# State space history of a hybrid decoder step: its inputs and token tables put in place during the attention's last tiles, two token tiles per product

## The chip, the cores and the metric

The program runs on the 8 cores of one Trainium2 chip. Each core runs the same instructions on its own data, and no core talks to another. The metric is the device time in microseconds (us) of the slowest core for one execution; smaller is better.

## The reference

One layer of a decoder trunk with three parallel groups of heads: an RG-LRU, an S5 state space with complex diagonal state, and a dilated sliding-window attention. It is evaluated for a prompt of 4,096 tokens and for 8 short samples. The part that the change touches is the state space of the prompt:

```
# u: input of the group (tokens, 16 groups of 16 channels); state: 16 groups x 64 complex numbers
dt = exp(log_dt)
a  = exp((lam_re + i lam_im) dt)                  # one complex factor per state number
bu = u @ (coef * b)                               # each token's input to the state
x[t] = a x[t-1] + bu[t]                           # scan over all tokens
y[t] = Re(x[t] @ c) + d u[t]
y    = gelu(y); y = y * sigmoid(y @ glu_w + glu_b); y = y * silu(gb)
```

Before the output projection the three groups are normalised and joined.

## The kernel before, in words

Each core owns 512 of the 4,096 prompt tokens (OWN) and one sample. It projects x for all tokens up to its own end, so that no core waits for another: the 3,584 tokens ahead of its own (HIST, 28 tiles of 128, HT = 28) are its history. Four stages follow each other with a barrier of all engines between them: `project` (the products with the input weights), `attend` (12 attention tiles), `ssm` with `ssm_gate` (state space and the sample's attention) and `project_out`. Nothing is planned by a scheduler: in each stage every engine has a list of instructions written out by hand, with semaphores between them. SyncE (SP) issues all DMAs, so its list is the order of the DMA queue.

The state space takes the history only as the state ahead of the core's own tokens. It is worked out by tiles. `table` (16 groups of 128x128) holds, for a token's place in a tile of 128, the powers of a by which it counts at the tile's end. It is built from two small factors (`down_c` for the 8 tokens of a chunk, `down_b` for 16 chunks) by two products and a sum of 128x2048 on VectorE (`powers`, L2005 to L2008), then transposed on TensorE in four stages (`turn_table`, L1823) with a copy out by ScalarE (`copy_stage`, L1961). Per pair of groups (HPAIRS = 8 pairs) TensorE multiplies the table by all 28 tiles of u (`history`, L1847: two products with 448 = 28 x 16 columns, fp32). VectorE weighs the result by each tile's own power of a (`tile_re`, `tile_im`; L2022 and L2023, 2 x 28 x 16 = 896 elements each) and sums over the tiles (L2025, 1,792 elements a partition). u of the history comes from HBM in four loads into `uh` (L1746), which `project` wrote to `u_all`, token by token (L642). TensorE and VectorE each have their 8 pairs strung between other work: transposes of the state's weights (`turn_weights`, L1818), transposes of the own tokens' u (`turn_u`, L1829), products by distance (`by_distance`, L1835), and the sample's attention (`sample.scores` L2333, `sample.turn` L2347, `sample.values` L2363). GpSimd meanwhile masks the sample's q (L2319), works out the phases `cs` (L1772), the imaginary half of `rr` (`out_of_state`, L1719 to L1722; the real half is VectorE's), a memset of `u_dm`, and after the DMAs L1751 the `rate` (L1803). `into_state` (L1858) waits for the last pair to be read (`hist_read`), and the scan over the own chunks is L2079.

In `attend`, tile u is scored in visit u and weighed in visit u + 2 (LAG). SP's list per visit: the load of V for tile u, after the weighing of tile u - 2 (`load_v`, L1373 to L1378); at tiles 3, 5, 7 and 9 half of the sample's cached K or V (L1460); the store of tile u - 2 (L1466), which is four DMAs for the wide tiles 8 to 11. GpSimd gathers K for tiles 4 to 11 (L1486, L1488), the wide ones in three copies each. VectorE adds the bias and takes the minimum from PSUM (L1601), ScalarE takes the exponential (L1629), TensorE transposes (L1530) and weighs (L1546, L1549).

Of the kernel before, what the change touches and what calls it, by code (L numbers as in the profile page):

```python
# [18 lines left out]
ALU = mybir.AluOpType  # L19
ACT = mybir.ActivationFunctionType  # L20
# [369 lines left out]
def project(nc, t, keep, early):  # L390
    with ExitStack() as ctx:
# [214 lines left out]
        def _(sp):  # L606
# [23 lines left out]
            def store_z(v):  # L630
# [11 lines left out]
                sp.dma_start(t["u_all"][v * P:v * P + n, :], first).then_inc(z_stored[s], 16)  # L642
# [724 lines left out]

def load_v(sp, t, early, tile):
# [43 lines left out]
def attend(nc, t, keep, late, early):  # L1412


    with ExitStack() as ctx:
# [7 lines left out]
        pT = f.sb("pT", [P, HEADS, 2, P])  # L1423
        o, o_stored = late["o"], late["o_stored"]
# [5 lines left out]
        weighed = early["weighed"]  # L1430
# [15 lines left out]
        def _(sp):  # L1446
# [23 lines left out]
        def _(pool):  # L1470
# [5 lines left out]
            for tile in TILES:  # L1476
                if tile.level == 0:
                    continue
                s = tile.u % SLOTS
                if tile.u >= len(TILES) // 3 + SLOTS:  # L1480
                    pool.wait_ge(s_done, HEADS * (tile.u - SLOTS + 1))
# [7 lines left out]
                last.then_inc(k_copied, 1)  # L1489

# [149 lines left out]
STAGE_LHS, STAGE_TABLE, STAGE_U, STAGE_LAG = 0, 8, 12, 16  # L1640
STAGES = 20
FOUR = 4
HPAIRS = GROUPS // 2


def ssm(nc, t, keep, late):
    with ExitStack() as ctx:
# [3 lines left out]
        wv = late["wv"]  # L1651
        rr = f.sb("s_rr", [P, 2, GROUPS, CH + 1, GC])
        turn_i = f.sb("s_turn", [P, P])
        pick = f.sb("s_pick", [P, 3, P])
        uh = f.sb("s_uh", [P, HT, D_SSM])

        chunked = f.sb("s_chunked", [P, 2 * 2 * HT * GC + 2 * GROUPS * GC])
        ug = chunked[0:CHUNKS, 0:CH * D_SSM].rearrange("p (c e) -> p c e", c=CH)
        gb = ug
        prod = chunked[:, 0:4 * HT * GC]  # L1660
        U = chunked[:, 4 * HT * GC:]
# [6 lines left out]
        table_h = f.sb("s_table_h", [P, 2 * GROUPS * CHUNKS])  # L1668
        table = table_h[:, 0:GROUPS * P].rearrange("p (g n) -> p g n", g=GROUPS)
        h = table_h.rearrange("p (x g k) -> p x g k", x=2, g=GROUPS)  # L1670

        lags_z = f.sb("s_lags_z", [P, 2 * GROUPS * CHUNKS])
        AT_LAGS = 32
        lags = lags_z[AT_LAGS:AT_LAGS + GC, 0:GROUPS * P]
# [24 lines left out]
        loaded, ug_loaded, uh_loaded, dm_loaded = (f.sem(f"s_{n}") for n in ("loaded", "ug_loaded", "uh_loaded", "dm_loaded"))  # L1699
# [3 lines left out]
        table_step, rr_re, rr_im, gathered = f.sem("s_table"), f.sem("s_rr_re"), f.sem("s_rr_im"), f.sem("s_gathered")  # L1703
# [1244 lines left out]
```

## Time and profile before

| | us |
|---|---|
| median of 3 runs | 903.68 |
| the runs | 919.25, 903.68, 901.57 |
| the profiled execution's own time | 899.84 |
| its span, slowest core (core 2) | 898.1 |
| spans of the 8 cores | 891.7 to 898.1 |
| TensorE busy | 788.0 (88% of the span) |
| VectorE, ScalarE, GpSimd busy | 542.5, 454.7, 268.1 |

The span goes from the first to the last instruction of a core. The profile page gives the busy time of each engine, the chain of waits that ended last, and the costliest groups of instructions. The trace answers questions on one line, one tile or one stretch. PE is TensorE, PEld its loads of weights (beside its products), DVE is VectorE, ACT ScalarE, POOL GpSimd, SP SyncE; SPq marks the DMAs that SP issues. L1847 is line 1847 of the kernel before.

### The profile page before, as it was taken

What the parts mean: (1) busy time and instruction counts of PE and PEld (TensorE: products, weight loads), DVE (VectorE), ACT (ScalarE), POOL (GpSimd) and SP (SyncE); (2) the same over time, 40 slices, a digit from 0 to 9 for tenths busy, and PEclk for the clock granted to TensorE, in tenths of its full rate; (3) what the DMA queues carried; (4) which work ended last, traced back from release to release, by engine and by line L of the source; (5) the groups of instructions that cost most, each with busy time, mean ns of one, the idle gap of its engine ahead of it and who ended that gap; (6) DMA issues with size and microseconds to landing.
All of it is one profiled execution on the core that took longest, in us unless ns stands there. A gap on an engine that the chain in (4) does not pass through costs nothing. (4 is left out here: it accounts for less than half of the span.)

```text
span 898.1 us, 13522 instructions; the slowest of 8 cores (891.7 to 898.1 us)
## 1 busy us (share of the span) xinstructions
PE 788.0 (88%) x4989; PEld 648.0 (72%) x4989; DVE 542.5 (60%) x1079; ACT 454.7 (51%) x881; POOL 268.1 (30%) x444
## 2 busy tenths in 40 slices
PE   4589999999999999999999999948997398794897
PEld 4579988888888888888887587716874263673683
DVE  4257887564655745746737661366653689757854
ACT  5688888374473463562544642537652311066431
POOL 0222223700388888810000000038430952000300
PEclk9889999999999999999999999978988699796899
DMA  8546543312313304313062320057784701802232
GB/s 258 152 136 182 192 166 106 109 63 85 126 50 107 127 19 138 103 39 104 1 188 90 103 63 30 16 159 223 220 274 111 201 1 27 241 7 54 87 90 115
DMA packets 53454, 102.49 MB, mean 114 GB/s; under 512 B 10618, under 2 KB 39506, under 8 KB 50554
## 3 DMA queue, kind: packets, MB, share of 16 engines
q1 hardware_dynamic: 53388, 101.63, 36.8%
q8 instruction: 39, 0.64, 0.3%
q14 instruction: 27, 0.22, 0.1%
HBM read 81.39 MB, written 19.62 MB: 112 GB/s over the span
## 5 line engine op out<-in xcount | busy, mean ns | idle before, releaser
L781 PE MATMUL tok_ps<-w_hi,x_hi 128*128 128x512 f32 (+2 forms) x512 | 201.4, 393 | 9.2 <-DMA qk_gain<-in_qk_gain 6.9
L782 PE MATMUL tok_ps<-w_lo,x_hi 128*128 128x512 f32 (+2 forms) x512 | 195.1, 381 | 0.0
L783 PE MATMUL tok_ps<-w_hi,x_lo 128*128 128x512 f32 (+2 forms) x512 | 194.2, 379 | 0.0
L758 PE MATMUL ch_ps<-x_hi,w_hi 128*128 128x256 f32 (+1 forms) x432 | 130.8, 303 | 13.9 <-DVE w_lo L1031 11.4
L759 PE MATMUL ch_ps<-x_lo,w_hi 128*128 128x256 f32 (+1 forms) x432 | 123.6, 286 | 0.0
L760 PE MATMUL ch_ps<-x_hi,w_lo 128*128 128x256 f32 (+1 forms) x432 | 123.4, 286 | 0.0
L781 PEld LDWEIGHTS tok_ps<-w_hi,x_hi 128*128 128x128 f32 (+1 forms) x512 | 96.4, 188 | 30.8 <-issue 7.7
L931 ACT ACTIVATE z<-tok_ps,rs 128x1024 f32<-128x1024 f32 (+2 forms) x38 | 33.9, 908 | 159.1 <-PE tok_ps L783 126.0
L783 PEld LDWEIGHTS tok_ps<-w_hi,x_lo 128*128 128x128 f32 (+1 forms) x512 | 96.3, 188 | 21.9 <-issue 0.6
L782 PEld LDWEIGHTS tok_ps<-w_lo,x_hi 128*128 128x128 f32 (+1 forms) x512 | 96.7, 189 | 20.9 <-issue 0.6
L1079 DVE SCALAR_TENSOR_TENSOR xc<-yaT_xa,few,xc 128x256 f32<-128x256 f32 x144 | 81.1, 567 | 31.3 <-ACT xc L900 27.9
L758 PEld LDWEIGHTS ch_ps<-x_hi,w_hi 128*128 128x128 f32 x432 | 83.7, 194 | 15.6 <-DVE x_lo L1191 9.3
L759 PEld LDWEIGHTS ch_ps<-x_lo,w_hi 128*128 128x128 f32 x432 | 84.0, 194 | 0.8
L760 PEld LDWEIGHTS ch_ps<-x_hi,w_lo 128*128 128x128 f32 x432 | 83.5, 193 | 0.0
L1356 POOL TENSOR_TENSOR s_wv<-s_x,s_un 128x2048 f32<-128x2048 f32 x2 | 7.3, 3670 | 208.1 <-PE tok_ps L783 208.0
L768 PE MATMUL turns_ps<-xc,w_gates 128*128 128x256 f32 x192 | 51.6, 392 | 13.1 <-ACT qT_gates L908 11.5
L598 POOL TENSOR_TENSOR x_lo<-x_raw,x_hi 128x2048 fp32r<-128x2048 f32 x6 | 27.5, 4590 | 111.3 <-ACT x_hi L875 111.3
L1166 DVE COPY kT_stage<-turns_ps 128x384 f32<-128x384 f32 (+1 forms) x21 | 11.3, 537 | 69.1 <-PE turns_ps L807 69.0
L1072 DVE TENSOR_TENSOR yaT_xa<-ch_ps,rs_row 128x256 f32<-128x256 f32 x48 | 19.7, 419 | 52.1 <-PE ch_ps L760 52.1
L768 PEld LDWEIGHTS turns_ps<-xc,w_gates 128*128 128x128 f32 x192 | 33.3, 191 | 18.1 <-issue 12.9
L1629 ACT ACTIVATE p<-p,o 128x256 f32<-128x256 f32 (+1 forms) x72 | 33.7, 469 | 20.9 <-DVE o L1601 20.9
L907 ACT ACTIVATE qT_gates<-turns_ps,few 128x256 f32<-128x256 f32 (+1 forms) x51 | 23.2, 455 | 31.5 <-PE turns_ps L768 31.4
(374 smaller groups left out, 1613.6 us busy)
## 6 DMA issues: line engine op xcount, KB each, us to landing
x_tok<-in_x_tok SPq DMA_DIRECT2D x32, 512.0 KB, 5.3
x_raw<-in_xT SPq DMA_DIRECT2D x15, 1024.0 KB, 7.0
w_ring<-in_w_hist SPq DMA_DIRECT2D x11, 384.0 KB, 5.6
mid_u_all<-z SPq DMA_DIRECT2D x32, 128.0 KB, 2.1
s_cache<-in_w_out SPq DMA_DIRECT2D x8, 512.0 KB, 10.2
mid_v_all<-z SPq DMA_DIRECT2D x20, 192.0 KB, 2.2
mid_kT_all<-kT_stage SPq DMA_DIRECT2D x20, 192.0 KB, 2.8
v_tiles<-mid_v_all SPq DMA_DIRECT2D x20, 192.0 KB, 5.3
```

Source lines behind the costliest of these rows:

```text
L598: nc.gpsimd.tensor_tensor(lo(b), x_raw[:], hi(b).bitcast(F32), ALU.subtract).then_inc(split_pool, 1)
L758: pe.matmul(out, w_hi[:, k, cols], xh[:, k, 0:n], start=(k == 0), stop=False)
L759: pe.matmul(out, w_hi[:, k, cols], xl[:, k, 0:n], start=False, stop=False)
L760: last = pe.matmul(out, w_lo[:, k, cols], xh[:, k, 0:n], start=False, stop=(k == KT - 1))
L768: last = pe.matmul(gate_ps[:, m, 0:width(b)], wg[:, m, c], conv_out(b, c), start=True, stop=True)
L781: pe.matmul(out, xh, w_hi[:, k, c0:c1], start=(k == 0), stop=False)
L782: pe.matmul(out, xh, w_lo[:, k, c0:c1], start=False, stop=False)
L783: last = pe.matmul(out, xl, w_hi[:, k, c0:c1], start=False, stop=(k == KT - 1))
L907: act.activation(r[:, c, 0:n], gate_ps[:, 0, 0:n], ACT.Tanh, scale=0.5, bias=vec[:, 1, c:c + 1]).then_inc(r_out, 1)
L931: act.activation(z[0:n, s, 0:cols], tok_ps[0:n, v % 2].rearrange("p g n -> p (g n)")[:, 0:cols], ACT.Copy, scale=rs[0:n, rs_col(v):rs_col( ...
L1079: op = v.scalar_tensor_tensor(conv_out(b, c), conv_in(b, c, k), cw[:, c, k:k + 1], conv_out(b, c), ALU.mult, ALU.add)
L1629: act.activation(rows, rows, ACT.Exp, scale=-1.0, bias=o[:, s, D_ATT + h:D_ATT + h + 1], accum_out=o[:, s, D_ATT + HEADS + h:D_ATT + HEADS ...
```

## The change

- `project` stores u of the history's 28 tiles to a new tensor `u_hist` of shape [128, 28, 256] (the token's place in its tile first), so that a partition's 28 rows lie behind each other; `u_all` keeps only the own tokens and the sample's.
- `history_places` puts `uh`, the constants `turn` and `pick`, `table_h` and `lags_z` over places that the attention's K and bias held. SP loads `uh` in four quarters during the attention: two ahead of V of tile 10 (after the last K copy), one behind it, and one behind V of tile 11. The loads of the ssm stage are gone, and that of `ug` comes first there.
- GpSimd builds two tables in the attention: six operations of 128x256 ahead of its K copy of tile 9 (`table_of_tile_before`: `down_w`, which is `down_b` times the power of one tile), and behind its last K copy three operations of 128x2048 (table of the tile) and twelve of 128x512 (table of the tile before), in `history_tables`. VectorE's three table operations of the ssm stage are gone.
- A product takes two token tiles: `table_far` with the even tiles, then `table` with the odd ones, into the same PSUM columns (224 = 14 x 16 each). VectorE's multiplies take 448 elements and its sum 896, with the weight of the odd tile.
- In the ssm stage both tables are transposed first (8 transposes per batch, four batches, copied out by ScalarE and VectorE one half each), the pairs are strung anew, the weights' stages come behind the third pair, VectorE's half of `rr` comes behind the second pair, and `lags` moves to another place. ScalarE's square of ya and GpSimd's `rate` wait for other semaphores.

```diff
-                sp.dma_start(t["u_all"][v * P:v * P + n, :], first).then_inc(z_stored[s], 16)
+                u_out = t["u_hist"][:, v] if v < HT else t["u_all"][v * P - HIST:v * P - HIST + n, :]
+                sp.dma_start(u_out, first).then_inc(z_stored[s], 16)
...
+def table_of_tile_before(nc, pool, keep, down_w, shift, shifted):
...
+    for n, (out, a, b, op) in enumerate(steps):
+        if n:
+            pool.wait_ge(shifted, n)
+        nc.gpsimd.tensor_tensor(out, a, b, op).then_inc(shifted, 1)
...
+def history_tables(nc, pool, keep, hist, down_w, tabled):
...
+    tt(near, part(down_c[:, 0], "c", every), part(down_b[:, 0], "b", every), ALU.mult)
+    tt(far, part(down_c[:, 1], "c", every), part(down_b[:, 1], "b", every), ALU.mult)
+    tt(near, near, far, ALU.add)
+    for g in range(0, GROUPS, n):
+        gs = slice(g, g + n)
+        tt(far[:, gs], part(down_c[:, 0], "c", gs), part(down_w[:, 0], "b", gs), ALU.mult)
+        tt(temp, part(down_c[:, 1], "c", gs), part(down_w[:, 1], "b", gs), ALU.mult)
+        tt(far[:, gs], far[:, gs], temp, ALU.add)
...
+def load_history(sp, t, hist, a, b):
+
+    n = HT // 4
+    for m in range(a * n, b * n, n):
+        sp.dma_start(hist["uh"][:, m:m + n], t["u_hist"][:, m:m + n]).then_inc(hist["uh_loaded"], 16)
...
             def visit(tile, back):
+                if tile is not None and tile.u == len(TILES) - 2:
+                    sp.wait_ge(k_copied, len(TILES) - len(TILES) // 3)
+                    load_history(sp, t, hist, 0, 2)
                 if tile is not None and tile.u >= SLOTS:
                     sp.wait_ge(pv_done, tile.u - SLOTS + 1)
                     load_v(sp, t, early, tile)
+                if tile is not None and tile.u == len(TILES) - 2:
+                    load_history(sp, t, hist, 2, 3)
+                if tile is not None and tile.u == len(TILES) - 1:
+                    load_history(sp, t, hist, 3, 4)
...
+                if tile.u == len(TILES) - 3:
+                    table_of_tile_before(nc, pool, keep, down_w, shift, shifted)
                 if tile.u >= len(TILES) // 3 + SLOTS:
                     pool.wait_ge(s_done, HEADS * (tile.u - SLOTS + 1))
...
+            pool.wait_ge(scored, HEADS * (2 * len(TILES) // 3))
+            pool.wait_ge(k_copied, len(TILES) - len(TILES) // 3)
+            pool.wait_ge(shifted, 6)
+            history_tables(nc, pool, keep, hist, down_w, tabled)
...
+            sp.dma_start(ug, t["u_all"].rearrange("(k c) e -> k c e", c=CH)).then_inc(ug_loaded, 16)
             sample.loads(sp)
...
-            rows = t["u_all"][0:HIST, :].rearrange("(m p) e -> p m e", p=P)
-            for m in range(0, HT, HT // 4):
-                sp.dma_start(uh[:, m:m + HT // 4], rows[:, m:m + HT // 4]).then_inc(uh_loaded, 16)
...
-            pool.wait_ge(dm_loaded, 16 * CH)
+            pool.wait_ge(hist_done, HPAIRS)
             nc.gpsimd.tensor_copy(rate, column(mag[:, CH], CHUNKS)).then_inc(rated, 1)
...
+            def turn_tables(b):
+                if b:
+                    pe.wait_ge(near_out, b)
+                    pe.wait_ge(far_out, b)
+                for x, (of, done) in enumerate(((table, near_done), (table_far, far_done))):
+                    for n in range(FOUR):
+                        last = pe.transpose(stage_ps[:, x, n * P:(n + 1) * P], of[:, b * FOUR + n], keep["ident"][:])
+                    last.then_inc(done, 1)
...
-                    last = pe.matmul(pair_ps[p % 2][:, n, 0:HT * GC], table[:, g], uh[:, :, g * GC:(g + 1) * GC], start=True, stop=True)
+                    out, u = pair_ps[p % 2][:, n, 0:HM * GC], uh[:, :, g * GC:(g + 1) * GC].rearrange("p (m x) e -> p x m e", x=2)
+                    pe.matmul(out, table_far[:, g], u[:, 0], start=True, stop=False)
+                    last = pe.matmul(out, table[:, g], u[:, 1], start=False, stop=True)
...
-            for k in range(STAGE_LHS, STAGE_TABLE):
-                stage(k, turn_weights)
-            pe.wait_ge(table_step, 3)
-            for k in range(STAGE_TABLE, STAGE_U):
-                stage(k, turn_table)
-            pe.wait_ge(stage_out, STAGE_U)
-            pe.wait_ge(uh_loaded, 64)
-            history(0)
-            history(1)
-            sample.scores(pe, 0)
-            sample.scores(pe, 1)
+            turn_tables(0)
+            turn_tables(1)
+            pe.wait_ge(hist["uh_loaded"], 64)
+            history(0)
+            turn_tables(2)
+            history(1)
+            turn_tables(3)
+            sample.scores(pe, 0)
+            history(2)
+            sample.scores(pe, 1)
+            for k in range(STAGE_LHS, STAGE_LHS + 4):
+                stage(k, turn_weights)
+            history(3)
+            sample.scores(pe, 2)
+            for k in range(STAGE_LHS + 4, STAGE_U):
+                stage(k, turn_weights)
+            history(4)
             pe.wait_ge(gathered, 1)
             for k in range(STAGE_U, STAGE_LAG):
                 stage(k, turn_u)
-            history(2)
-            sample.scores(pe, 2)
+            history(5)
             pe.wait_ge(rr_re, 3 * len(RR_RE))
             pe.wait_ge(loaded, 64)
-            stage(STAGE_LAG, by_distance)
-            history(3)
-            for k in range(STAGE_LAG + 1, STAGES):
+            for k in range(STAGE_LAG, STAGES):
                 stage(k, by_distance)
             sample.turn(pe)
-            history(4)
-            history(5)
+            history(6)
             sample.values(pe)
             pe.matmul(s1_ps[:, 0:GROUPS], turn_i[:], x0.rearrange("p g n -> p (g n)"), start=True, stop=True).then_inc(xi_done, 1)
-            history(6)
             history(7)
...
+            def copy_near(b):
+                act.wait_ge(near_done, b + 1)
+                act.activation(table[:, b * FOUR:(b + 1) * FOUR].rearrange("p g n -> p (g n)"), stage_ps[:, 0], ACT.Copy).then_inc(near_out, 1)
...
+            copy_far(0)
+            copy_far(1)
             history(0)
+            copy_far(2)
+            history(1)
+            copy_far(3)
             sample.lows(v, 0)
+            v.wait_ge(sample.q_masked, PAIRS)
+            out_of_state(v, v, 0, keep["qT_gates"], RR_RE, rr_re, ALU.add)
             sample.lows(v, 1)
-            history(1)
+            history(2)
+            history(3)
             sample.lows(v, 2)
-            history(2)
+            history(4)
             sample.normalise(v)
-            history(3)
+            history(5)
             sample.spread(v)
-            for p in range(4, HPAIRS):
+            for p in range(6, HPAIRS):
                 history(p)
```

## Rows read from the trace of the kernel before

**Rows 1.** Timeline, start of the ssm stage: start us, us, engine line operation, idle and releaser

```profile
698.16 8.93 SPq L1746 DMA_DIRECT2D s_uh<-mid_u_all  x4
...
716.45 6.16 PE L1847 MATMUL s_pair<-s_uh,s_table_h 128*128 128x448 f32 x8 [13.37 <-DMA s_uh<-mid_u_all]
...
719.81 1.09 DVE L2022 TENSOR_TENSOR s_chunked<-s_pair,s_turns 128x896 f32<-128x896 f32 x1 [9.01 <-PE s_pair L1847]
```

**Rows 2.** Groups of VectorE, 692.9 to 775: count, busy us, mean ns, idle before

```profile
L2025 DVE TENSOR_REDUCE s_chunked<-s_chunked 128x64 f32<-128x1792 f32 x8 | 25.3, 3166 | 0.3
L2022 DVE TENSOR_TENSOR s_chunked<-s_pair,s_turns 128x896 f32<-128x896 f32 x8 | 8.6, 1080 | 10.0 <-PE s_pair L1847 9.8
...
L1720 DVE TENSOR_TENSOR s_lags_z<-s_bc,s_pw 128x1280 f32<-128x1280 f32 (+1 forms) x2 | 3.6, 1806 | 0.0
...
L2008 DVE TENSOR_TENSOR s_table_h<-s_table_h,s_lags_z 128x2048 f32<-128x2048 f32 x1 | 2.6, 2597 | 0.0
```

**Rows 3.** Timeline, last pairs, state products and the first scan

```profile
761.47 3.25 PE L1847 MATMUL s_pair<-s_uh,s_table_h 128*128 128x448 f32 x8
...
770.77 7.09 PE L1858 MATMUL s_pair<-s_uT,s_wv 128*128 128x65 f32 x32 [6.04 <-DVE s_chunked L2023]
...
782.51 3.68 PE L1858 MATMUL s_pair<-s_uT,s_wv 128*128 128x65 f32 x32
...
787.36 0.69 DVE L2079 TENSOR_TENSOR_SCAN s_lags_z<-s_lags_z 128x260 f32<-128x260 f32 x1
```

**Rows 4.** Stretches: length, busy us per engine, granted TensorE clock, DMA share, GB/s

```profile
656.00:674.00 18.00, 16.47 (x313) 12.56 (x311) 9.37 (x40) 8.84 (x37) 5.25 (x5) 0.83 1.00 337
674.00:693.00 19.00, 12.70 (x313) 8.22 (x305) 5.54 (x25) 4.05 (x15) 0.06 (x1) 0.86 0.39 108
698.00:715.00 17.00, 3.92 (x27) 2.66 (x25) 12.66 (x7) 5.97 (x9) 16.29 (x12) 0.70 0.91 256
716.00:722.00 6.00, 5.55 (x8) 2.53 (x8) 2.15 (x3) 0.00 (x0) 4.08 (x8) 0.50 0.01 3
...
771.00:780.00 9.00, 9.00 (x38) 8.55 (x39) 5.96 (x15) 0.00 (x0) 0.00 (x0) 0.50 0.98 313
...
674.00:678.00 4.00, 4.00 (x106) 2.74 (x99) 1.67 (x13) 3.07 (x13) 0.00 (x0) 0.93 0.38 104
```

**Rows 5.** Timeline, waits for DMAs in the attention's last tiles

```profile
662.20 0.32 DVE L1601 CUSTOM_DVE_ANT_0 p<-s_ps,bias 128x160 f32<-128x160 f32 x1 [3.30 <-DMA mid_o_all<-o]
...
677.08 0.34 SPq L1373 DMA_DIRECT2D v_tiles<-mid_v_all  x1
...
684.90 0.16 PEld L1546 LDWEIGHTS o_ps<-v_tiles,pT 128*32 128x32 f32 x8 [2.08 <-DMA v_tiles<-mid_v_all]
```

**Rows 6.** GpSimd: last K copy, idle behind it (timeline), and its operations by form

```profile
658.91 3.70 POOL L1486 COPY k_tiles<-kT 128x640 f32<-128x640 f32 x3 [1.37 <-PE s_ps L1511]
...
692.94 0.21 POOL L1766 MEMSET s_ones<- 128x128 f32 x1 [30.33 <-POOLq L61]
...
L1719 POOL TENSOR_TENSOR s_rr<-s_bc,s_pw 128x2048 f32<-128x2048 f32 x1 | 3.9, 3875 | 9.9 <-PE s_stage L1829 9.9
L1772 POOL TENSOR_TENSOR s_uT<-s_cs,s_turns 128x256 f32<-128x256 f32 x2 | 3.3, 1628 | 0.2
...
L1772 POOL TENSOR_TENSOR s_uT<-s_cs,s_turns 128x512 f32<-128x512 f32 x2 | 2.1, 1059 | 0.2
```

**Rows 7.** Timeline and one group: pieces of TensorE's list and a wait of GpSimd

```profile
699.21 0.42 PEld L1818 LDWEIGHTS s_stage<-ident,s_wv 128*128 128x128 f32 x4 [0.42 <-ACT s_wv L1961]
...
L2333 PE MATMUL s_s<-s_cache,s_place 128*16 128x128 f32 x78 | 9.0, 273 | 0.0
...
743.93 0.59 ACT L1961 ACTIVATE s_lags_z<-s_stage 16x512 f32<-16x512 f32 x1 [1.26 <-PE s_stage L1837]
...
751.94 8.59 PE L2363 MATMUL s_s<-s_cache,s_place 128*48 128x384 f32 x26 [0.84 <-DVE s_place L2410]
753.00 1.05 POOL L1803 COPY s_lags_z<-s_mag 128x1040 f32<-128x1040 f32 x1 [8.21 <-DMA s_u_dm<-s_lags_z]
```

More of the change, by code:

```diff
@@ new lines, in history_tables, with tt, part @@
+def history_tables(nc, pool, keep, hist, down_w, tabled):
+    steps = [0]
+    def tt(out, a, b, op):
+        if steps[0]:
+            pool.wait_ge(tabled, steps[0])
+        nc.gpsimd.tensor_tensor(out, a, b, op).then_inc(tabled, 1)
+        steps[0] += 1
+    down_c, down_b = keep["tables"]["down_c"], keep["tables"]["down_b"]
+    near, far = tokens_down(hist["table_h"]), tokens_down(hist["lags_z"])
+    n = PICK // P
+    temp = hist["turn_pick"][:].rearrange("p (g b c) -> p g b c", g=n, b=TBL)
+    def part(x, of, gs):
+        count = gs.stop - gs.start
+        if of == "c":
+            return x[:, gs].rearrange("p g (o c) -> p g o c", o=1).broadcast_to([P, count, TBL, CH])
+        return x[:, gs].rearrange("p g (b o) -> p g b o", o=1).broadcast_to([P, count, TBL, CH])
+    every = slice(0, GROUPS)
+    tt(near, part(down_c[:, 0], "c", every), part(down_b[:, 0], "b", every), ALU.mult)
[6 more added lines that the diff above has]
+        tt(far[:, gs], far[:, gs], temp, ALU.add)
@@ L1409, in power, with attend @@
     return pw[:, x].rearrange("p n (g o) -> p g n o", o=1)[:, :, n:n + 1].broadcast_to([P, GROUPS, 1, GC])
-def attend(nc, t, keep, late, early):
+def attend(nc, t, keep, late, early, hist):
     with ExitStack() as ctx:
@@ L1423, in attend @@
         pT = f.sb("pT", [P, HEADS, 2, P])
+        down_w, shift = f.sb("down_w", [P, 2, GROUPS, TBL]), f.sb("shift", [P, GROUPS, TBL])
         o, o_stored = late["o"], late["o_stored"]
@@ L1634, in _, with ssm @@
             visits(visit)
-STAGE_LHS, STAGE_TABLE, STAGE_U, STAGE_LAG = 0, 8, 12, 16
-STAGES = 20
+STAGE_LHS, STAGE_U, STAGE_LAG = 0, 8, 12
+STAGES = 16
 FOUR = 4
 HPAIRS = GROUPS // 2
-def ssm(nc, t, keep, late):
+HM = HT // 2
+def ssm(nc, t, keep, late, hist):
     with ExitStack() as ctx:
@@ L1819, in turn_weights @@
                 return last
-            def turn_table(out, k):
-                for n in range(FOUR):
-                    last = pe.transpose(out[:, n * P:(n + 1) * P], table[:, (k - STAGE_TABLE) * FOUR + n], keep["ident"][:])
-                return last
+            def turn_tables(b):
[6 more added lines that the diff above has]
+                    last.then_inc(done, 1)
             def turn_u(out, k):
@@ L1978, in _ @@
             sample.copy_out(act)
-            act.wait_ge(sample.q_masked, PAIRS)
+            act.wait_ge(dm_loaded, 16 * CH)
             act.activation(y_sq.rearrange("p c n -> p (c n)"), yaT.rearrange("p c n -> p (c n)"), ACT.Square).then_inc(ya_squared, 1)
@@ L2771, in program @@
             late["o_stored"] = [late[f"o_stored{j}"] for j in range(UNROLL)]
-            attend(nc, t, keep, late, early)
-        ssm(nc, t, keep, late)
+            hist = history_places(nc)
+            hist["uh_loaded"] = stay.sem("uh_loaded")
+            attend(nc, t, keep, late, early, hist)
+        ssm(nc, t, keep, late, hist)
         project_out(nc, t, keep, late)
```

93 lines of the change are left out of this document (55 added, 38 removed).

## The prediction

> **What bounds the kernel now.** I read the spans of the cores first (891.7 to 898.1 us, so every core does the same and the slowest, core 2, is not an outlier), then the page's lines, and then, because the chain of waits reaches back only to 823 us, the timeline and the waits of the stretch that the change touches: the end of the attention (640 to 693 us on core 2) and the first 94 us of the state-space stage (692.98 to 787.36). All times below are core 2's, and T0 = 692.98 is the start of the state-space stage.
>
> In that stage the history's input is late. SP issues its four loads at 698.16 and TensorE waits 13.37 us for them; VectorE, done with its own tables, then idles 9.01 us until the first product [rows 1]. From there VectorE sets the pace: each of the 8 pairs costs two multiplies of 128x896 (1.08 us each) and a reduction of 1,792 elements a partition (3.17 us), 5.3 us a pair and 43 us in all; three table operations of about 2.6 us each stand ahead of them [rows 2]. TensorE waits 6.04 us for the last pair and starts the state products at 770.77, T0 + 77.8 [rows 3]. From the scan at 787.36 on nothing is edited, so what the change is worth is the shift of that scan.
>
> In the attention's end the queue of DMAs is the resource: it is full from 656 to 674 (share 1.00 at 337 GB/s) and empties at about 675.5 (0.38 of 674 to 678), after which 61% of 674 to 693 is free. That is 19 x 0.61 x 337 = 3.9 MB of room for a history of 3.67 MB: it fits, just [rows 4]. VectorE waits there 3.30 us for a store, and TensorE 2.08 us for the V tile of the last attention tile, issued at 677.08 and there at 684.90 [rows 5].
>
> **The change, part by part.**
>
> *The stores of u.* As many, of the same bytes, into another order. Each partition's piece stays 1 KB, and the products of the projection cover them. 0; at most 1 us either way.
>
> *The history's loads, moved ahead.* Two quarters go out ahead of tile 10's V, one behind it, one behind tile 11's V. So 3 x 896 KB = 2.75 MB stand ahead of tile 11's V. The queue that emptied at 675.5 empties 2.75/0.337 = 8.2 us later, 683.7; V (0.98 MB) takes 2.9 more and about 1 to land: 687.6 against 684.90, so the last attention tile is 2.7 us late. At the rate at which the history was loaded before (256 GB/s, rows of 1 KB) it would be 6.1. The full queue holds rows of this sort beside longer ones, and the history's rows are now 7 KB, so I take 2.7 and keep 0 and 6.1 as ends. Tile 10's V is late by as much, but its own weighing has slack ahead of tile 11's. The first wait in the SP queue (8 tiles of K copied) is met when GpSimd ends its last copy, begun at 658.91 [rows 6]; behind it in SP's queue stand V of tile 10 and the stores of tiles 8 to 11, and nobody reads those stores until the output stage. The last quarter follows tile 11's V by 2.7 us, about 690: ready when the stage starts. All four issue instructions leave the stage.
>
> The Trainium skill, DMA: Bandwidth & Descriptors, "Queues, rings and completion order", says that each DMA engine consumes descriptors in ring order. The wait of 3.30 us for a small store fits it; were it otherwise, V would not be late and the sum would be 2.7 us better.
>
> *Tables on GpSimd.* Six operations of 128x256 go between its K copies of tiles 8 and 9: between the 1.63 us that such an operation took beside VectorE's work and half the 1.06 of a 128x512 one, so 3 to 10 us, I take 7. The gap ahead of tile 9's copy hides some 3 us of it, and tile 9's scores are read only after VectorE's 3.30 us wait [rows 5], so 0 (up to 2 if the store comes early). The last K copy then ends at about 664.5. Behind it: three operations of 128x2048 (3.9 each) and twelve of 128x512 (1.06, with hand-offs 1.17), 25.7 us, to 690.2. They lie in an idle of 30.33 us, whose end is the attention's end; with that end at 695.7 there are 4 us of margin [rows 6].
>
> The Trainium skill, SBUF — State Buffer, "SBUF: two separate sides", says that a VectorE operation with two SBUF inputs and a GpSimd operation that reads SBUF lock each other out. The attention's VectorE work has one input in PSUM, so by it the tables are not slowed; this is as the sum has it, and the third rival is what they cost otherwise.
>
> *The stage's start.* The weights' transposes move back and table batches come first. A batch is 8 transposes: twice 0.42 to 0.66 us at the full clock, up to double at the half clock that this stage starts with, then a copy of 0.6 on ScalarE and VectorE each. Two batches: T0 + 4.1. The first two pairs at the half clock, 3.08 each as before (same columns in all, since two products of 224 replace one of 448), with the third batch between: T0 + 11.8.
>
> *TensorE's list from there*, as ordered in the change, at the full clock: the fourth batch 1.1; three score groups of 3.0 plus 0.3 = 9.9; pairs 2 to 6, five of 1.7 = 8.5; twelve stages of transposes of 0.65 (a 0.42 load and the copy's pace) = 7.8; four by-distance stages of 0.59 + 1.26 = 1.85, 7.4; the sample's turn 1.1; its values 8.6 + 0.8; a small product 0.4; the last pair 1.7; hand-offs 1.5; VectorE's read of the last pair 1.1. Sum 49.9 [rows 3, 7]. So the state products start at T0 + 61.7 and not 77.8: 16.1 us earlier.
>
> *VectorE's own list*: a pair is now 2 x 0.55 + 1.6 + 0.15 = 2.85, 22.8 in all, half of 43; four copies 2.6; the operations of rr, moved behind pair 1, about 10 (1.8 each, six); the sample's about 9. 44 us: less than 61.7, so VectorE is no longer the bound and TensorE is. GpSimd's product table (3 x 3.9), a memset, and the eight DMAs (8.21 us) [rows 6, 7] must be done before VectorE's first state operation. They start when the u turns end, about T0 + 36, and end at T0 + 59: hidden by 4 us.
>
> *The clock.* The idle 6.04 us before the state products was followed by 0.50 of the clock (1.2 GHz) from 771 to 780: 32 products took 7.09 us, and at the full clock 3.68 [rows 3, 4]. Now the last pair comes only 1 us ahead of them. Worth between 0 and 4.6; from the products' start to the scan it was 16.6 us, I take 13.5: 3.1 gained.
>
> **Sum.** -16.1 - 3.1 + 2.7 = -16.5 us. The profiled execution took 899.84 (span 898.1 and 1.7 around it), so 883.3 of that kind. The two close runs shown are 901.57 and 903.68, middle 902.6; less 16.5 is 886.1. I say 886.0.
>
> **Rivals.**
> 1. *Everything in the shadow.* The loads fit the free room without delaying V (3.9 MB of room speaks for it, the order of the queue against), and the clock is full from the third batch on: -16.1 - 4.6 - 3 (two pairs at 1.63, not 3.08) = about -24: 879.
> 2. *TensorE at half clock.* Its idle pieces before each hand-off keep it at 1.2 GHz, as from 716 to 722 (0.50). Five pairs of 3.08 cost 7 more, and the clock's 3.1 is not won: -16.5 + 10 = -6.5: 896. The dense work after 722 speaks against.
> 3. *GpSimd is last in the attention.* Its tables wait whenever VectorE works, some 8 us of 664 to 690; they end at 698.2, the stage starts at 699.5: +6.6 and not +2.7: 890.
> 4. *The history's rows are slow to read* (a write of 1 KB pieces 28 KB apart, read with the same pitch), with the V tile behind them: the delay is 3.73/r - 8.4 for a rate r in MB/us, and from r = 0.133 down it eats all of the 19.2 gained. At 0.110 it is 25.5: 908.9, slower than before. The 256 GB/s of the load before speaks against [rows 4].
>
> **Chances.** Forecast 0.42; rival 1 0.20; rival 2 0.13; rival 3 0.20; rival 4 0.05. A measurement of this kernel tells about 2% from no change, here 18.1 us, so the line is at 885.6: half of the forecast's cases and rival 1 lie below it. Faster by over 2%: 0.42; within: 0.55; slower: 0.03. Range 878 to 896: from rival 1 to rival 2.
>
> **What would show it.** Tile 11's V lands near 687.6; the stage starts near 695.7 and no engine waits for uh; GpSimd's last table ends before SP's last store; a reduction takes 1.6 us; the state products start 62 us after the stage's start, right behind the last pair, at the full clock; VectorE waits for TensorE between pairs 6 and 7 (the sample's values). Wrong if uh or V lands after 692, if GpSimd ends the attention, or if VectorE is without idle time in the stage.

## The result, and the profile after

The changed kernel takes 896.22 us (median of 11 runs) beside 906.14 us for the kernel before on the same chip: a ratio of 0.9897, 95% interval [0.9863, 0.9932], so about 9.3 us less. The ratio is taken from the fast runs alone; in the slow ones the cores of one die show a lower clock. The gain is under the 2% that the prediction asked for, and the median lies just outside the forecast range of 878 to 896. The forecast was 886.0, a gain of 16.5. It stood on 902.6 for the kernel before, which took 906.14 here: of the 10.2 us that were missed, some 3.5 are the kernel before, and the rest is gain that did not come.

To see where the difference went, I cut the time into pieces that every core has. All numbers are means over the 8 cores of one profiled execution of each kernel, in us: T0 is the start of the state-space stage, "products" the start of the state products, "scan" the first scan.

| | before | after | difference | forecast |
|---|---|---|---|---|
| T0 | 691.3 | 699.3 | +8.0 | +2.7 |
| products, counted from T0 | 76.5 | 64.6 | -11.9 | -16.1 |
| scan, counted from the products | 17.0 | 13.2 | -3.8 | -3.1 |
| scan | 784.8 | 777.1 | -7.7 | -16.5 |
| span | 895.3 | 887.5 | -7.8 | |

Two of the three terms missed, the attention by 5.3 us and TensorE's way to the products by 4.2. The rows below are of core 3, the slowest (893.9 us).

First the end of the attention, timeline of SP and TensorE (start us, us, engine line operation, idle and releaser):

```profile
668.71 1.33 SPq L1440 DMA_DIRECT2D s_uh<-mid_u_hist  x2
671.99 0.32 SPq L1448 DMA_DIRECT2D v_tiles<-mid_v_all  x1
...
680.45 0.34 SPq L1448 DMA_DIRECT2D v_tiles<-mid_v_all  x1
680.83 0.45 SPq L1449 DMA_DIRECT2D v_tiles<-mid_v_all  x1
...
684.39 0.39 PE L1619 MATMUL pT_ps<-ident,p 128*32 128x128 f32 x1 [1.77 <-issue]
687.60 0.44 PE L1635 MATMUL o_ps<-v_tiles,pT 128*32 128x64 f32 x8 [2.82 <-DMA v_tiles<-mid_v_all]
...
692.04 2.82 PE L1619 MATMUL pT_ps<-ident,p 128*128 128x128 f32 x12
694.80 0.44 PE L1635 MATMUL o_ps<-v_tiles,pT 128*32 128x64 f32 x8
...
694.80 0.20 PEld L1635 LDWEIGHTS o_ps<-v_tiles,pT 128*32 128x32 f32 x8 [0.42 <-DMA v_tiles<-mid_v_all]
...
v_tiles<-mid_v_all SPq DMA_DIRECT2D x1, 192.0 KB, 13.9
```

The last line is from the list of DMAs: the second part of a V tile, issued in 674 to 693, takes 13.9 us from issue to landing. The V tile for which TensorE stands still is that of tile 10, issued at 671.99 behind the first two quarters of the history and used at 687.60. Tile 11's V is just as tight: its second part is issued at 680.83 and lands at 694.76, and the last weighing loads its first weights at 694.80. Over the eight cores, tile 10's V lands 8.2 us later than before (mean 684.2 for 676.0) and tile 11's 7.9 us later (691.2 for 683.3); the weighing of tile 10 starts within 0.05 us of the landing in all eight cores, the weighing of tile 11 within 0.3 us in six. Before the change tile 11's V was the late one [rows 5], in three of the cores. On core 3 everything from 684 to the end of the attention runs at half the clock (0.50, 1.2 GHz), as the stretches of core 3 show (length, busy us of TensorE, weight load, VectorE, ScalarE and GpSimd, granted clock, DMA share, GB/s); the DMA queues are full to 694, where before they emptied at 675.5 [rows 4]:

```profile
674.00:694.00 20.00, 15.16 (x265) 9.12 (x264) 5.88 (x24) 3.56 (x14) 16.68 (x13) 0.59 1.01 309
...
684.00:700.00 16.00, 12.10 (x205) 6.91 (x205) 2.97 (x8) 0.98 (x2) 7.15 (x7) 0.50 0.71 222
```

GpSimd's tables are not what ends the attention. Their last operation starts at 690.35, and GpSimd then idles 11.25 us:

```profile
664.97 3.72 POOL L1413 TENSOR_TENSOR s_table_h<-s_un,s_turns 128x2048 f32<-128x2048 f32 x1
...
690.35 1.26 POOL L1413 TENSOR_TENSOR s_lags_z<-s_lags_z,s_turn_pick 128x512 f32<-128x512 f32 x1
...
702.87 0.20 POOL L1853 MEMSET s_ones<- 128x128 f32 x1 [11.25 <-POOLq L61]
```

In the stage itself nobody waits for the history any more, against 13.37 us before [rows 1]. The groups of VectorE on core 3, 699 to 775 (count, busy us, mean ns, idle before), answer to [rows 2]:

```profile
L2121 DVE TENSOR_REDUCE s_chunked<-s_chunked 128x64 f32<-128x896 f32 x8 | 13.4, 1672 | 0.3
L2496 DVE TENSOR_SCALAR s_place<-s_place 16x408 f32<-16x408 f32 x3 | 9.4, 3189 | 0.0
L2118 DVE TENSOR_TENSOR s_chunked<-s_pair,s_turns 128x448 f32<-128x448 f32 x8 | 4.9, 614 | 11.7 <-PE s_pair L1945 11.6
L2119 DVE TENSOR_TENSOR s_chunked<-s_pair,s_bc 128x448 f32<-128x448 f32 x8 | 4.9, 609 | 0.0
```

A pair went from 5.3 us to 2.9, as forecast. The second line is the surprise: three scalings of the sample's weights, of 16x408 elements, take 3.19 us each on the mean, while a multiply of 128x448, more elements in each of 8 times as many partitions, takes 0.61. The timelines of VectorE, GpSimd and TensorE around them:

```profile
738.02 0.60 DVE L2118 TENSOR_TENSOR s_chunked<-s_pair,s_turns 128x448 f32<-128x448 f32 x1
...
739.19 1.68 DVE L2121 TENSOR_REDUCE s_chunked<-s_chunked 128x64 f32<-128x896 f32 x1
...
740.95 9.42 DVE L2496 TENSOR_SCALAR s_place<-s_place 16x408 f32<-16x408 f32 x3
...
766.63 0.62 DVE L2118 TENSOR_TENSOR s_chunked<-s_pair,s_turns 128x448 f32<-128x448 f32 x1 [8.82 <-PE s_pair L1945]
...
735.89 3.88 POOL L1809 TENSOR_TENSOR s_rr<-s_bc,s_pw 128x2048 f32<-128x2048 f32 x1 [4.74 <-PE s_stage L1923]
739.74 3.85 POOL L1810 TENSOR_TENSOR s_u_dm<-s_bc,s_pw 128x2048 f32<-128x2048 f32 x1
743.67 4.52 POOL L1812 TENSOR_TENSOR s_rr<-s_rr,s_u_dm 128x2048 f32<-128x2048 f32 x1
748.24 1.91 POOL L1888 MEMSET s_u_dm<- 128x2048 f32 x1
...
750.43 1.14 PE L2451 MATMUL s_s<-ident,s_place 16*128 16x16 f32 x9 [5.73 <-DVE s_place L2496]
751.57 1.11 PE L1944 MATMUL s_pair<-s_uh,s_lags_z 128*128 128x224 f32 x2
...
754.86 9.03 PE L2467 MATMUL s_s<-s_cache,s_place 128*48 128x384 f32 x26
764.84 0.62 PE L1944 MATMUL s_pair<-s_uh,s_lags_z 128*128 128x224 f32 x2
...
767.84 5.66 PE L1956 MATMUL s_pair<-s_uT,s_wv 128*128 128x65 f32 x32 [1.25 <-DVE s_chunked L2119]
```

In the order of start the three take 2.87, 4.66 and 2.04 us; the scalings end 0.2 us behind the memset with which GpSimd ends its row of big operations, and TensorE, whose next item is the turn of the scaled weights, waits 5.73 us. After the wait it is at half the clock: a product of pair 6 takes 1.11 us at 751.57, and the same one of pair 7 takes 0.62 at 764.84.

### The profile page after: what moved, and what is told of

Its sections match the earlier page's. It is cut to its first block and busy times, and to the rows that moved or that the text cites. A ratio compares the mean times of both kernels' runs of the same rounds, so it can differ in the third digit from the quotient of the medians.

```text
span 893.9 us, 13653 instructions; the slowest of 8 cores (880.7 to 893.9 us)
## 1 busy us (share of the span) xinstructions
PE 794.7 (89%) x5037; PEld 659.3 (74%) x5037; DVE 528.7 (59%) x1080; ACT 454.5 (51%) x881; POOL 293.0 (33%) x465
## 5 line engine op out<-in xcount | busy, mean ns | idle before, releaser
L759 PE MATMUL ch_ps<-x_hi,w_hi 128*128 128x256 f32 (+1 forms) x432 | 130.7, 302 | 14.3 <-DVE w_lo L1032 11.9
L1080 DVE SCALAR_TENSOR_TENSOR xc<-yaT_xa,few,xc 128x256 f32<-128x256 f32 x144 | 83.4, 583 | 30.6 <-ACT xc L901 27.2
L759 PEld LDWEIGHTS ch_ps<-x_hi,w_hi 128*128 128x128 f32 x432 | 83.4, 193 | 16.1 <-DVE x_lo L1192 9.8
L1167 DVE COPY kT_stage<-turns_ps 128x384 f32<-128x384 f32 (+1 forms) x21 | 11.3, 538 | 69.9 <-PE turns_ps L808 69.9
```

Of the source, the lines that this page charges most:

```text
L759: pe.matmul(out, w_hi[:, k, cols], xh[:, k, 0:n], start=(k == 0), stop=False)
L1080: op = v.scalar_tensor_tensor(conv_out(b, c), conv_in(b, c, k), cw[:, c, k:k + 1], conv_out(b, c), ALU.mult, ALU.add)
```

## Experiments

Three questions: what the scalings cost, why the attention ends 8 us later, and what the second table is worth. T0 and the other pieces are means over the cores, as in the table above.

### What the scalings cost

**x3_scale_act.** VectorE's three scalings go to ScalarE, ahead of its copy of the third by-distance stage.

```diff
-        for x in range(PAIRS):
-            m = dve.tensor_scalar(w[:, x], w[:, x], self.den[:, x:x + 1], None, ALU.mult)
-        m.then_inc(self.scaled, 1)
+    def scale_act(self, act):
+        act.wait_ge(self.den_inv, 1)
+        for x in range(PAIRS):
+            m = act.activation(self.w[:, x], self.w[:, x], ACT.Copy, scale=self.den[:, x:x + 1])
+        m.then_inc(self.scaled, 1)
```

> The changed kernel with the sample's three scalings of 16x408 on ScalarE instead of VectorE, put between two of its copies. Theory (each VectorE scaling waits for a whole operation of GpSimd, 9.4 us for three where TensorE then idles 5.7): the three take under 3 us, TensorE's wait ahead of the sample's turn falls from 5.7 us to under 2, and the whole is 4 to 5 us faster than the changed kernel. Rival (the wait comes from the late exponentials or from the by-distance stages): TensorE's wait stays above 4 us.

Measured: ratio to before 0.9824 [0.9807, 0.984], 6.6 us less than the changed kernel where 4 to 5 were expected; T0 698.6; products at T0 + 57.2 instead of 64.6. The timelines of core 6 (ScalarE, TensorE, GpSimd):

```profile
741.07 1.69 ACT L2482 ACTIVATE s_place<-s_place 16x408 f32<-16x408 f32 x3
...
744.04 0.73 PE L2453 MATMUL s_s<-ident,s_place 16*128 16x16 f32 x9
...
747.05 8.59 PE L2469 MATMUL s_s<-s_cache,s_place 128*48 128x384 f32 x26 [0.49 <-DVE s_place L2519]
...
735.31 3.87 POOL L1809 TENSOR_TENSOR s_rr<-s_bc,s_pw 128x2048 f32<-128x2048 f32 x1 [4.74 <-PE s_stage L1923]
739.14 3.86 POOL L1810 TENSOR_TENSOR s_u_dm<-s_bc,s_pw 128x2048 f32<-128x2048 f32 x1
743.09 4.59 POOL L1812 TENSOR_TENSOR s_rr<-s_rr,s_u_dm 128x2048 f32<-128x2048 f32 x1
```

The three take 1.69 us on ScalarE, beside the same GpSimd operations. TensorE has no wait ahead of the turn, and stays at the full clock (the turn 0.73 for 1.14, the values 8.59 for 9.03). GpSimd's three operations take what they took beside the blocked scalings (3.87, 3.86, 4.59 for 3.88, 3.85, 4.52): only VectorE paid.

**x4_pool_waits.** The other way to part them: the scalings stay on VectorE, and GpSimd's table waits until they are done.

```diff
             pool.wait_ge(stage_done, STAGE_LAG)
+            pool.wait_ge(sample.scaled, 1)
             out_of_state(nc.gpsimd, ...)
```

> The changed kernel with one more wait: GpSimd's product table (three operations of 128x2048) starts only when the sample is scaled; the scaling stays on VectorE. Theory (lock between GpSimd's operation and VectorE's scaling): one scaling takes about 0.6 us and not 3.2, TensorE's wait of 5.7 us is gone, GpSimd is some 7 us later and its DMAs land about 63 us behind the stage's start, just at the need, so the whole is 3 to 5 us faster. Rival (the scaling is slow by itself or by ScalarE's copies): it stays at 3.2 us each and the whole gets slower by GpSimd's delay.

Measured: ratio 0.9821 [0.9807, 0.9836]; products at T0 + 59.7. The timeline of core 4:

```profile
742.38 1.10 DVE L2497 TENSOR_SCALAR s_place<-s_place 16x408 f32<-16x408 f32 x3
743.52 0.17 DVE L2502 TENSOR_TENSOR s_place<-s_place 16x24 f32<-16x24 f32 x1
743.72 3.82 DVE L2504 TENSOR_TENSOR s_place<-s_place 16x24 f32<-16x24 f32 x1
...
743.66 3.85 POOL L1809 TENSOR_TENSOR s_rr<-s_bc,s_pw 128x2048 f32<-128x2048 f32 x1 [11.06 <-DVE s_place L2497]
```

All three scalings together now take 1.10 us, where they took 9.42. What is caught instead is a multiply of 16x24, two instructions on: the one before it took 0.17 us, this one, which starts 0.06 us behind GpSimd's operation, takes 3.82 and ends 0.03 us behind it. TensorE's wait ahead of the turn is gone here too; it waits 0.80 us for the blocked multiply one item later, and the products are 2.5 us later than in x3. So it is neither the data nor the instruction but whether GpSimd's operation has started. The two experiments agree, and the wait for the shared resource is shown from both sides.

The Trainium skill, SBUF — State Buffer, "SBUF: two separate sides", says that VectorE and GpSimd share one port pair of SBUF under an exclusive lock, which a VectorE operation in a two-port mode, or one with two SBUF inputs beside a GpSimd operation that reads SBUF, has to hold for its whole length. The rows agree: blocked are the scalings (SBUF to SBUF; the third waits beside a memset, 2.04 us) and the 16x24 multiply (two SBUF inputs); not blocked beside the same GpSimd operations are the pair's multiplies, with one input in PSUM, and the reduction (0.60 and 1.68 us at 738.02 and 739.19 of the changed kernel, beside GpSimd's operation from 735.89 to 739.77).

### Why the attention ends later

**x1_late_loads.** The history is loaded in the stage again, behind the stage's other loads; the tables stay on GpSimd in the attention.

```diff
-                    load_history(sp, t, hist, 0, 2)
...
-                    load_history(sp, t, hist, 2, 3)
...
-                    load_history(sp, t, hist, 3, 4)
...
             sp.dma_start(ya_gain[:], ...).then_inc(ya_gain_loaded, 16)
+            load_history(sp, t, hist, 0, 4)
```

> The changed kernel with the history's four loads put back to the start of the state-space stage, behind the sample's loads; tables and products as changed. Theory (the loads delay V of tiles 10 and 11, and that makes the attention end 8 us late): the stage starts at 690 to 694 us again, mean over the cores about 691.5 and not 699.3; TensorE then waits some 15 us for uh, so the whole is 5 to 9 us slower than the changed kernel, about level with the kernel before. Rival (GpSimd's tables beside the attention slow it): the stage still starts near 699.

Measured: ratio 1.0001 [0.9978, 1.0024]; T0 693.7, 5.6 us earlier than in the changed kernel. But TensorE waits 12.3 to 16.1 us for the history in the stage, and the products start at T0 + 77.8 instead of 64.6. On core 4, the slowest:

```profile
717.17 1.11 PE L1944 MATMUL s_pair<-s_uh,s_lags_z 128*128 128x224 f32 x2 [15.81 <-DMA s_uh<-mid_u_hist]
```

**x9_no_tables** and **x10_nothing_there.** Two memsets stand in for the 21 GpSimd operations (six, three and twelve) that compute the tables (the results lack the history's sums), with the loads as changed and with the loads late.

```diff
-                    table_of_tile_before(nc, pool, keep, down_w, shift, shifted)
...
-            history_tables(nc, pool, keep, hist, down_w, tabled)
+            nc.gpsimd.memset(hist["table_h"][:, 0:GROUPS * P], 0.0)
+            nc.gpsimd.memset(hist["lags_z"][:, 0:GROUPS * P], 0.0)
```

> The changed kernel with the history loads where the change puts them, but without the eighteen GpSimd operations that compute the two tables: two memsets of zero stand in their place, so the history's sums are left out of the result and their instructions stay. Question: which part of the attention's delay (stage start at 699.3 on the mean of the cores, 691.3 before; 693.7 when the loads are late) comes from the tables. Theory A (the loads alone delay the V tiles): start at 698 to 700, ratio to before 0.988 to 0.992. Theory B (the tables cost what the late loads leave, some 2.4 us, by taking part of the SBUF time of the other engines): start at 696.5 to 697.5, ratio near 0.987.

> The same, and the history's loads issued in the stage as well: nothing of the change is left in the attention's last tiles but the order of u's rows in memory, and the result lacks the history's sums as in x9_no_tables. If the tables cost the attention 2.4 us, the stage starts at 691 to 692 as before the change (691.3); if they cost nothing, at 693 to 694 as with the late loads alone (693.7), and then what is left over is scatter between programs or the other order of u's rows. The time itself, near 905, tells little.

Measured: 0.9904 [0.9868, 0.994] and 0.9987 [0.9961, 1.0013]. With x1 and the changed kernel they make a square; the columns are mean times over the cores, in order, of TensorE's last pieces in the attention (from its timeline on each core):

| | transposes 10 | weighing 10 | weighing 11 | its end | T0 |
|---|---|---|---|---|---|
| before | 676.4 | 678.6 | 684.2 | 687.7 | 691.3 |
| x10: neither | 678.0 | 680.5 | 686.1 | 689.7 | 693.3 |
| x1: tables | 677.3 | 679.9 | 686.2 | 690.2 | 693.7 |
| x9: loads | 677.2 | 684.7 | 691.9 | 695.6 | 699.2 |
| after: both | 678.0 | 684.3 | 691.6 | 695.7 | 699.3 |

The loads cost 5.9 and 5.6 us, the tables 0.1 and 0.5, which is less than the scatter between kernels. The remaining 2.0 us of the 8.0 are there in x10 too, where nothing of the change is left in these tiles, and 1.6 of them already at the transposes of tile 10. So they come from further ahead: the order of u's rows in memory, or scatter between programs. Which, no run here tells; kernels whose attention is the same differ in T0 by up to 2.1 (698.6 in x3, 700.7 in x4).

The cost of the loads shows in two places. From the transposes of tile 10 to its weighing it is 6.3 us instead of 2.2 before (by the square 3.7 and 5.0 more with the loads than without): there the V tile is late, and in four of eight cores the transposes are broken by 1.21 to 4.00 us of "issue" as well. From weighing 10 to weighing 11 it is 7.3 instead of 5.6 (1.0 and 1.6 by the square): the only wait in there is 0.57 us on one core, but through the weighing of tile 10 the clock is at 0.50 (1.2 GHz) in seven of eight cores, in one before. In four cores it was at 0.50 already at the transposes, as in four before. And the slower clock is not the only bound in that stretch: tile 11's V lands 0.3 us ahead of its weighing on the mean, so TensorE at the full clock would have waited for it instead.

**x2_v_first** and **x7_all_last.** Is it the order in the queue? x2 issues the first two quarters behind tile 10's V and the other two behind tile 11's, x7 all four behind tile 11's V. The edit of x7:

```diff
-                    load_history(sp, t, hist, 0, 2)
...
-                    load_history(sp, t, hist, 2, 3)
...
                 if tile is not None and tile.u == len(TILES) - 1:
-                    load_history(sp, t, hist, 3, 4)
+                    sp.wait_ge(k_copied, len(TILES) - len(TILES) // 3)
+                    load_history(sp, t, hist, 0, 4)
```

> The changed kernel with V of tile 10 loaded ahead of all history loads, two quarters behind it and two behind V of tile 11. Theory (V of tile 10, late behind two quarters, starts a chain of weighing, turning and weighing): V of tile 10 is no longer waited for, the stage starts at 694 to 696 on the mean and not 699.3, uh is still there in time, and the whole is 3 to 5 us faster than the changed kernel. Rival 1 (V of tile 11 alone counts, behind the same bytes or nearly): under 2 us of change. Rival 2 (GpSimd's tables): no change of the stage's start.

> The changed kernel with all four quarters of the history loaded behind V of tile 11, none ahead of it. With V of tile 10 first the stage's start moved only from 699.3 to 698.2 (mean of the cores), and with all loads out of the attention to 693.7: theory now is that what counts is the bytes queued while tiles 10 and 11 are still to be weighed, however ordered (V of tile 11, TensorE's own stalls of 1 to 4 us in its stream, and the half clock after each). Then with none ahead the stage starts at 693 to 695, uh lands at about 696 and TensorE asks for it at start + 4: at most 2 us of wait, and the whole is 3 to 5 us faster than the changed kernel. Rival (the two quarters beside tile 10 cost nothing, the other 2 us come from GpSimd): the start stays above 697.

Measured: x2 0.9865 [0.9846, 0.9884], T0 698.2; x7 0.9868 [0.9846, 0.9891], T0 696.4. Both expectations were too good: T0 moves by 1.1 us in x2 and 2.9 in x7, of the 5.6 to 5.9 that the loads cost, and both intervals overlap that of the change as it is. The landings of the V tiles say why (means over the cores; the last column is the time from the first transpose of tile 10 to the end of the last weighing, and leaves out what happened ahead of it):

| | V 10 lands | weighing 10 | V 11 lands | weighing 11 | stretch |
|---|---|---|---|---|---|
| before | 676.0 | 678.6 | 683.3 | 684.2 | 11.3 |
| x1: late loads | 677.4 | 679.9 | 683.8 | 686.2 | 12.8 |
| after | 684.2 | 684.3 | 691.2 | 691.6 | 17.7 |
| x2: V 10 first | 680.0 | 683.0 | 690.0 | 690.4 | 15.2 |
| x7: both V first | 678.3 | 681.5 | 685.8 | 687.5 | 13.6 |

x2 frees tile 10, whose V is then there 3.0 us ahead, but tile 11's V still stands behind two quarters and lands only 1.2 us earlier; the last weighing starts 0.4 us behind that landing. x7 frees both: a V tile's 768 KB part lands 6.0 us after its issue and not 11.3 (slowest core), and 4.1 of the 6.4 us that the stretch had grown are won back. What is left shows in the last weighing, 4.9 us instead of 3.5, with stops of "issue" of 0.28 to 2.32 us in five of eight cores. T0 shows less than that, because in the four kernels with V first the transposes of tile 10 begin at 678.8 to 680.1 and in the seven others with the change's edits at 677.2 to 678.1. What delays them was not tested.

### What the second table is worth

**x5_one_table.** One table and one product of 448 columns a group, with reductions of 1,792 elements as before; the loads, the order of the stage and GpSimd's work on the near table stay as changed.

```diff
-                    pe.matmul(out, table_far[:, g], u[:, 0], start=True, stop=False)
-                    last = pe.matmul(out, table[:, g], u[:, 1], start=False, stop=True)
+                    last = pe.matmul(pair_ps[p % 2][:, n, 0:HT * GC], table[:, g], uh[:, :, g * GC:(g + 1) * GC], start=True, stop=True)
```

> The changed kernel without the second table: GpSimd builds only the table of the tile, TensorE transposes only that, a product takes all 28 tiles (448 columns) and VectorE multiplies 896 and sums 1,792 elements per pair as before. Loads and the order of the pairs as changed. Theory (halving VectorE's work per pair is worth little more than it frees, since TensorE's list bounds the stage at about 60 us): VectorE's list is about 62 us long and its waits lie in between, so the products of the state start 68 to 72 us behind the stage's start and not 64.6, and the whole is 3 to 8 us slower than the changed kernel. It also tells whether the twelve operations on GpSimd slow the attention: if so, the stage starts 2 us earlier than 699.3. Rival (the pairing is where the gain lies): 15 us or more slower.

Measured: ratio 0.9994 [0.9974, 1.0014], some 9 us slower than the changed kernel (0.9897); products at T0 + 73.4; T0 699.2. Worth more than expected. VectorE sets the pace again, and TensorE waits for it and falls to the lower clock. The timeline of core 0:

```profile
734.97 3.33 PE L1937 MATMUL s_pair<-s_uh,s_table_h 128*128 128x448 f32 x4 [4.96 <-DVE s_chunked L2111]
...
755.42 1.14 PE L2439 MATMUL s_s<-ident,s_place 16*128 16x16 f32 x9 [4.05 <-DVE s_place L2484]
...
761.96 10.07 PE L2455 MATMUL s_s<-s_cache,s_place 128*48 128x384 f32 x26 [2.03 <-DVE s_place L2502]
```

The same product took 1.67 us at the full clock (at 722.84 of this run) and takes 3.33 here; the values take 10.07 for 8.59. So the change is two halves that need each other: without the early loads (x1) or without the second table (x5) nothing is left of it. Both of these kernels still have the scalings beside GpSimd's tables.

### The two gains together

**x6_v_first_act** is x2 with x3, **x8_last_act** is x7 with x3.

> V of tile 10 ahead of the history and the scaling on ScalarE: 1 us from the order (measured 1.1 on the stage's start) and 6.6 from the scaling: a ratio of 0.979 to 0.982. As good as the version with all loads last only if the order of the loads does not matter.

> Both repairs together: all history loads behind V of tile 11, and the sample's scaling on ScalarE. If the two losses are apart from each other, the gains add: 6.6 us (measured for the scaling) and 3 to 5 for the loads, so a ratio of 0.977 to 0.980 to the kernel before. If they overlap, it is no better than the scaling alone, 0.982.

Measured: x6 0.9786 [0.9758, 0.9814]; x8 0.9776 [0.9754, 0.9798], 885.9 us, the fastest of all, about 20 us under the kernel before and 11 under the changed one, and the only one whose whole interval lies beyond 2%. The scalings carry it: x3 alone gave 0.9824. What the order of the loads adds on top is 0.4 to 0.5% in the times (the intervals of x3 and x6 overlap, those of x3 and x8 do not). In the profiles the stretch from the transposes of tile 10 to the last weighing falls from 17.8 us in x3 to 15.6 in x6 and 13.6 in x8, but in x8 it begins 2.8 us later and the products start 1.4 us later behind T0, so that the mean scans of the two profiled executions differ by only 0.2 us (769.5 and 769.3).

## Why the prediction was wrong

- **Wrong: the last attention tile "is 2.7 us late".** The sum let the queue empty at 683.7 and gave V 2.9 + 1 = 3.9 us from there to its landing. Rows 5 have the same tile at 7.8 us from issue (677.08) to use (684.90) in a queue that had emptied before. With 7.8 behind 683.7 it lands at 691.5, 6.6 us late. Measured: 689.9 on core 2 and 691.2 on the mean, 5.0 and 7.9 later than before; 1.6 of the 7.9 are a later issue, the rest is a longer time from issue to landing. Rival 1, in which V is not delayed, falls with it.
- **Wrong: "Tile 10's V is late by as much, but its own weighing has slack ahead of tile 11's."** It lands 8.2 us later, and the slack was 2.6 (1.4 to 4.1 over the cores). Tile 10's weighing stands directly ahead of tile 11's transposes and weighing on TensorE, so what is beyond the slack goes on to them, and at half the clock. This chain and tile 11's V reach the last weighing within 0.3 us of each other, so tile 11's V alone would have held the attention back nearly as long, which is why x2 won so little. By the square the loads cost 5.6 to 5.9 of the 8.0; 2.0 more belong to no edit in these tiles.
- **Missing from the sum: the sample's scalings.** They were in "the sample's about 9" of VectorE's list, at the 1.3 us each that they had before. That list has a mean over the stage, and asks only whether VectorE keeps up. The change moved them beside GpSimd's 12 us of table work, and TensorE's next item waits for them: 7.4 us (x3 against the changed kernel). I had gone through the attention with that conflict in mind, where the VectorE work has an input in PSUM, and not through the stage. The 1.3 us of before were already three times the 0.37 that they take unblocked in x4 (1.10 for three).
- **Too large: TensorE's list.** Without the lock's cost it ends at T0 + 57.2, not 61.7. The second pair was already at the full clock (1.7 and not 3.1), the stages of transposes took 0.58 and 0.38 each and not 0.65, and the hand-offs had been counted apart from waits that they lie in. This 4.5 hid part of the lock's 7.4, so the term as a whole missed by only 2.9 (64.6 for 61.7; the other 1.3 of the 4.2 is that core 2 stood at 77.8 before, and the mean of the cores at 76.5).
- **Right: the reduction (1.68 us for 1.6), the pair (2.9 for 2.85), VectorE no longer the bound** (11.7 us idle at its pair multiplies, 8.82 of them between pairs 6 and 7, where the values stand), and no wait for the history.
- **Right: the clock.** The first 32 state products took 7.1 us in all cores before and take 3.8 in five, 5.20 to 5.85 in three; from the products to the scan 3.8 us were won, 3.1 forecast.
- **Right: GpSimd's margin.** Its tables end 7.5 to 11.3 us ahead of the stage (4 forecast), and cost the attention 0.1 to 0.5 us, less than the scatter. Rival 3 falls. Of rival 2, half clock, a piece came true: pair 6 and the values, behind the 5.73 us wait.
- **Right, with more room than forecast: the product table's eight DMAs.** Nobody waits for them in the changed kernel. In x4, where GpSimd's table comes 6.4 us later behind T0, VectorE waits 1.0 to 1.2 us for them, so the cover is real and ends there.
- **Right: the history's rows are quick to read.** The queues ran at 309 GB/s from 674 to 694 (337 forecast); rival 4 falls. But one of the prediction's own signs of being wrong came true: in five cores the last quarter of uh, and in three tile 11's V, landed after 692 (to 696.8). For uh it did no harm, since TensorE asks for it only in the stage.

Sum by the parts, in means: attention +8.0 for +2.7, list -11.9 for -16.1, clock -3.8 for -3.1: -7.7 for -16.5.

## What to carry to other kernels

Before an instruction is moved on VectorE, look at what GpSimd does at its new place: a small SBUF-to-SBUF operation between two big ones costs the length of the big ones, and it is cheap to put it on ScalarE. When a load is put ahead of others in a full queue, price every transfer behind it by the time from issue to use that a row shows for it, not by its bytes over the rate, set its slack against that, and follow each to the end of the engine's list. And a wait on TensorE costs its own length plus the slower clock of what follows it.

## What the hardware showed that I had not expected

- Blocking goes both ways. GpSimd's multiplies of 128x2048 took 3.85 to 3.88 us whether VectorE's small ones queued for SBUF or not, and VectorE's 16x24 multiply took 3.82 for 0.17. But earlier in the stage GpSimd's multiply of 128x512 takes 4.10 us beside VectorE's half of rr (SBUF inputs), and 1.06 just before. It stands 0.31 us ahead of VectorE's first operation, so who starts first does not explain it by these starts (those of GpSimd are rough in a trace):

```profile
716.92 1.06 POOL L1859 TENSOR_TENSOR s_uT<-s_cs,s_turns 128x512 f32<-128x512 f32 x1
...
719.33 4.10 POOL L1859 TENSOR_TENSOR s_cs<-s_cs,s_turns 128x512 f32<-128x512 f32 x1
...
719.64 1.47 DVE L1809 TENSOR_TENSOR s_rr<-s_bc,s_pw 128x1280 f32<-128x1280 f32 x1
```

- TensorE stood still for 1.21 to 4.00 us as "issue", in the middle of one tile's transposes, in four of eight cores, while the DMA share was about 1.0; before the change, with the queues emptying, that place showed 0.43 in one core. At the scores of tile 11, where the queues are full in both, such pieces are in both kernels (0.25 to 2.79 in all eight cores after, 0.54 to 3.55 in five before). The page's DMA queues show transfers of kind "instruction" among the data:

```profile
q1 hardware_dynamic: 1230, 5.78, 99.9%
q8 instruction: 2, 0.03, 0.7%
```

  (packets, MB and share of the 16 engines, changed kernel, 674 to 693). The Trainium skill, Runtime: NRT & Kernel Launch, "Instruction fetch mechanics", says that each sequencer fetches its instructions by a DMA queue of its own. The times of these packets bear on it: all 11 stops of "issue" of over 0.25 us in the changed kernel from 655 us to the stage, and all 8 before the change, end 1.25 to 1.72 us behind the end of a 16 KB packet of q8, of which there is one every 3 to 12 us; over the twelve kernels it is 120 of 123 stops, at 0.95 to 1.72 us. So what ends the stops is shown as far as times can show it. That the full queues make the packet late fits the load (up to 4.00 us at a share of about 1.0, at most 0.83 before the change where the queues were emptying), and was not tested.
